# Differential attention with a pooling branch on 8 cores: the first four key tiles in one row, and other places for the Q chain, the scores and the attends

## Chip, cores and metric

One Trainium2 chip, 8 cores, one launch. Each core computes 64 of the 512 rows of the output; the keys are computed by every core for all 512 rows. No core talks to another. The time is that of the slowest core, in microseconds on the device.

## What is computed

```python
def reference(x, norm_w, w_in, ...):            # x [1, 512, 2048], w_in [2048, 6144]
    h = rms_norm(x, norm_w)
    q, k, v, g_a, u_p, g_p = split(h @ w_in)    # 1024 columns each
    # 8 heads, two components of 64 each
    q, k = rope(rms_norm(q, q_norm_w)), rope(rms_norm(k, k_norm_w))
    a = softmax(q0 k0 / 8) - lam * softmax(q1 k1 / 8)
    attn = rms_norm(a @ v, subln_w) * (1 - lam_init)
    pool = (centred means of u_p over 2, 4, 8, 16 rows, less u_p) @ w_pool * pool_scale
    mixed = concat(attn * silu(g_a), pool * silu(g_p))
    return x + mixed @ w_out                    # w_out [2048, 2048]
```

## The kernel before

**Tiles.** All weights come as 130 tiles of 128 x 1024 fp32 (512 KB) in one order, `tile_order` (L40). Kinds: K (16 tiles, the keys' weights), Q (own queries), P (the pool's gate), U (pool input), G (the attention's gate), W (`w_pool`), V, and O and A (`w_out`). Tile 0 of the order is K0, and "tile n" is the n-th. K tiles go in four rounds of four: a round computes two heads of keys, K0 to K3 those of round 0. A K tile is 24 matmuls of 512 columns (`k_tile`, L356): weights and x are each split into a high part and a rest, and three of the four products are taken. Round 0 also waits for the halves of x as they are made. All other tiles up to K15 are "own tiles": four matmuls against the core's own 64 rows (`own_tile` L393, `pool_tile`, `weight_tile`). `between` says how many own tiles stand behind each K tile. Before: K0 Q0 K1 Q1 K2 Q2 K3 Q3 K4, then five own tiles, K5 (tile 14), five, K6 (20), five, K7 (26), four, K8 (31), four, K9 (36) and so on. `at(T, j)` is the tile j places behind KT.

**Slots.** Tile n lands in one of ten raw slots, n mod 10, up to ten tiles past K15; later tiles also use 16 slots, `e_raw`, which lie where x's halves were and are free only when K15 is done. `load_tile` (L273) waits until the slot's last tile was used: for a K tile until its rest is made (`w_lo_ready`), for any other until TensorE is done with it (`w_used`). SP issues all loads, one after the other, each behind its wait.

**ScalarE and VectorE** each have their work written out by hand, and run it strictly in that order. ScalarE: `split_hi(T)` (L648, casts K tile T, waits for its landing and for K tile T-2), `split_xt` and `square_xt` (L661, L666) for x, `copy_own` (L683, copies the finished Q or other sums to `stack`), `q_square` and `q_norm` (L696), `k_square` (L714), `k_log`, `k_exp`, `k_high` (L728), `square_halo` (L672), `rstd` (L678), `softmax`, `at_high`. VectorE: `split_lo(T)` (L900), `split_xt` and `add_squares` (L911, L916), `k_copy` (L1018), `k_means` (L1025), `k_root`, `k_norm`, `k_partner`, `k_cos`, `k_sin`, `k_rotated`, `k_low` (L1055), `q_means`, `q_newton`, `q_scale`, `q_rotate`, `q_low` (L1007), `row_max`, `combine_rows`, `at_scale`, `at_low`. The chain of a round of keys is: copy out of PSUM, square, sums over 64 rows on TensorE (`key_sum`, L432), means, logarithm and exponential, a Newton step, norm, rotation, high part and rest. Then `score` (L438), the softmax, and `attend` (L447) of each head.

**TensorE** runs the tiles in order; `tasks(n)` (L547) says which small pieces run behind tile n: `sum_x` (sums of squares of x), `turn_q` (L468, turns the queries; waits for `copy_own`), `sum_q` (L473, waits for `q_square`), `key_sum` (waits for `k_square`), `score` (waits for `q_low` and `k_low`), `attend` (waits for `combine_rows`).

**x.** 16 blocks of 128 x 512 (256 KB) come by `load_xt` (L288) into 8 slots, each free again when its rest, its square and the own rows' part (GpSimd) are made. `square_xt` writes a ring of `X_SLOTS` squares, and `add_squares` adds them up.

The lines that hold ScalarE's casts and copies back:

```python
            def split_hi(T):
                n = at(T)
                act.wait_ge(*raw_landed(n))
                if T >= SPLIT:
                    act.wait_ge(w_used, at(T - SPLIT) + 1)
                nc.scalar.copy(w_hi[:, T % SPLIT, :], raw_tile(n)).then_inc(w_hi_ready, 1)
```

Of the kernel before, what the change touches and what calls it, by code (L numbers as in the profile page):

```python
# [6 lines left out]
F32R = mybir.dt.float32r  # L7
# [4 lines left out]
P = 128  # L12
CORES = 8
D = 2048
SEQ = 512
HD = 64
H = 8
# [22 lines left out]
def tile_order():  # L40

    own = [("Q", k) for k in range(KT)] + [("P", k) for k in range(KT)] + [("U", k) for k in range(KT)]
    own += [("G", k) for k in range(3)] + [("W", 0), ("W", 1)] + [("G", k) for k in range(3, KT)]
    pool_out = [("O", s, half) for half in range(2) for s in range(H)]
    between = [1, 1, 1, 1] + [5, 5, 5] + [4] * 9
    order = []
    for T in range(K_TILES):
        order.append(("K", T))
        order += own[:between[T]]
        own = own[between[T]:]  # L50
    order += own + pool_out[:10]
    order += [("V", k) for k in range(KT)]
    order += pool_out[10:]
    order += [("A", h, half) for half in range(2) for h in range(H)]
    return order
# [9 lines left out]
RAW, E_SLOTS, SPLIT = 10, 16, 2  # L65
E0 = LAST_K + RAW
X_AFTER = {}
D_SLOTS, XT_SLOTS, X_SLOTS, Z_SLOTS, XS_LOADS = 4, 8, 3, 4, 4


def slot_of(n):
# [20 lines left out]
def hybrid_rows(nc, t):  # L92
    with ExitStack() as ctx:
# [8 lines left out]
        def fixed(name, shape, dt=F32, at=None):  # L102
            size = 4
            for n in shape[1:]:
                size *= n
            size = -(-size // 32) * 32
            offset = place[0] if at is None else at
            if at is None:
                place[0] += size
                assert place[0] <= end, (name, place[0])  # L110
            return nc.alloc_sbuf_tensor_at(name, shape, dt, offset=offset), offset
# [10 lines left out]
        xt_raw, _ = fixed("xt_raw", [P, XT_SLOTS, SEQ], at=d_at)  # L122
        xs_raw, _ = fixed("xs_raw", [P, KT, ST, P], at=w_at)
        own_h, _ = fixed("own_h", [P, KT, OWN])
        at_hi, _ = fixed("at_hi", [P, ST, H, OWN], F32R)
        at_lo, at_lo_at = fixed("at_lo", [P, ST, H, OWN], F32R)
        at_scaled_sb, _ = fixed("at_scaled_sb", [P, ST, H, OWN], at=at_lo_at)
        x_acc, _ = fixed("x_acc", [P, SEQ], at=at_lo_at)
        x_sq, _ = fixed("x_sq", [P, X_SLOTS, SEQ], at=at_lo_at + SEQ * 4)
        x_own, _ = fixed("x_own", [P, A])  # L130
        stack, _ = fixed("stack", [P, 2, NB])
        sq, chain_at = fixed("sq", [P, 2, SEQ])
# [100 lines left out]
        def at(T, j=0):  # L233

            return K_AT[T] + j
# [4 lines left out]
        def raw_landed(n):  # L240

            return raw_in[SLOT[n]], 16 * len([m for m in range(1, n + 1) if SLOT[m] == SLOT[n]])

        def splits(T):

            return T + K_STEPS
# [25 lines left out]
        def _(sp):  # L272
            def load_tile(n):  # L273
                before = [m for m in range(n) if SLOT[m] == SLOT[n]]
                if before and ORDER[before[-1]][0] == "K":
                    sp.wait_ge(w_lo_ready, splits(ORDER[before[-1]][1]))
                elif before:
                    sp.wait_ge(w_used, before[-1] + 1)
                elif n >= E0:
                    sp.wait_ge(w_used, LAST_K + 1)  # L280
                sp.dma_start(raw_tile(n), t["w_tiles"][n]).then_inc(raw_in[SLOT[n]], 16)
# [20 lines left out]
            for k in range(K_STEPS):  # L302
                load_xt(k)
                load_piece(k)
            load_tile(1)
            sp.dma_start(lam[:, :, :], t["lam"]).then_inc(lam_in, 16)
            for k in range(K_STEPS, KT):
                load_xt(k)
                if k % K_STEPS == 0:
                    load_tile(at(k // K_STEPS))  # L310
                if k % K_STEPS == 1:
                    load_tile(at(k // K_STEPS, 1))
            sp.dma_start(consts[:, 0:C_COS], t["consts"][:, 0:C_COS]).then_inc(consts_in, 16)
            for n in range(at(4), STEPS):
                load_tile(n)
                if n == at(4, 2):
                    sp.dma_start(consts[:, C_COS:], t["consts"][:, C_COS:]).then_inc(consts_in, 16)
                if n == at(5):
                    sp.wait_ge(xt_lo_ready, KT)
                    sp.wait_ge(x_squared, KT)  # L320
                    sp.wait_ge(own_h_ready, KT)
                    sp.dma_start(halo[0:HROWS, :], t["x_halo"]).then_inc(halo_in, 16)
                if n == E0 + 12:
                    load_xs(0)
                if n == V_AT[0]:
                    load_xs(1)
                if n == V_AT[2]:
                    load_xs(2)
                if n == V_AT[4]:
                    load_xs(3)  # L330
                if n == V_AT[8]:
                    sp.dma_start(x_own[:, :], t["x_own"]).then_inc(x_own_in, 16)
# [6 lines left out]
        def _(pe):  # L339
# [206 lines left out]

            def tasks(n):  # L547

                if n == at(3, 1):
                    sum_x()  # L550
                if n == at(4, 1):
                    key_sum(0)
                    key_sum(1)
                if n == at(6, 2):
                    turn_q()
                if n == at(6, 4):
                    sum_q()
                if n == at(7, 3):
                    key_sum(2)
                    key_sum(3)  # L560
                if n == at(8, 1):
                    score(0)
                    score(1)
                if n == at(8, 4):
                    attend(0)
                    attend(1)
                if n == at(9, 2):
                    score(2)
                    score(3)
                if n == at(9, 3):  # L570
                    band(0)
                if n == at(10, 0):
                    attend(2)
                    attend(3)
                if n == at(10, 1):
# [63 lines left out]
        def _(act):  # L639
# [161 lines left out]

            act.wait_ge(vecs_in, 16)
            act.wait_ge(eps_set, 1)
            for k in range(KT):
                split_xt(k)
                if k < K_STEPS:
                    split_piece(k)
                if k % K_STEPS == 3 and k + 1 < KT:
                    split_hi(k // K_STEPS + 1)
                square_xt(k)  # L810
                if k == 8:
                    lambdas()
            split_hi(4)
            k_square(0)
            rstd(slice(0, NS), 1)
            split_hi(5)
            split_hi(6)
            k_log(0)
            k_exp()
            k_high(0)  # L820
            split_hi(7)
            copy_own(Q_BANK, 0, AT["Q", KT - 1], 0)
            split_hi(8)
            square_halo()
            q_square()
            q_norm()
            rstd(slice(ST, ST + 1), 2)
            k_square(1)
            split_hi(9)
            q_high()  # L830
            k_log(1)
            k_exp()
            softmax(0)
            softmax(1)
            k_high(1)
            at_high(0)
            at_high(1)
            split_hi(10)
            softmax(2)
            softmax(3)  # L840
            d_scale(0)
            at_high(2)
            at_high(3)
            split_hi(11)
            copy_own(GP_BANK, 1, AT["P", KT - 1], 0)
            d_scale(1)
            d_scale(2)
# [42 lines left out]
        def _(dve):  # L890
# [231 lines left out]
            dve.wait_ge(vecs_in, 16)  # L1122
            chain(nc.vector.memset(small[:, :], 1.0))
            nc.vector.memset(eps_t, EPS).then_inc(eps_set, 1)
            for k in range(KT):
                split_xt(k)
                if k < K_STEPS:
                    split_piece(k)
                if k % K_STEPS == 3 and k + 1 < KT:
                    split_lo(k // K_STEPS + 1)  # L1130
                if k >= 2:
                    add_squares(k - 1)
                if k == 7:
                    lam_sums()
            add_squares(KT - 1)
            split_lo(4)
            k_copy(0)
            x_means()
            eps_means()
            split_lo(5)  # L1140
            tables()
            k_means(0)
            split_lo(6)
            scaled_ident()
            k_root(0)
            k_norm(0)
            k_partner()
            k_cos()
            k_sin()
            k_rotated()  # L1150
            k_low(0)
            lam_sign()
            split_lo(7)
            split_lo(8)
            halo_mean()
            q_means()
            scaled_band()
            q_newton()
            q_scale()
            k_copy(1)  # L1160
            q_rotate()
            split_lo(9)
            q_low()
            k_means(1)
            k_root(1)
            k_norm(1)
            row_max(0)
            row_max(1)
            k_partner()
            combine_rows(0)  # L1170
            combine_rows(1)
            k_cos()
            k_sin()
            k_rotated()
# [2 lines left out]
            k_low(1)  # L1177
            at_low(0)
            at_low(1)
            split_lo(10)  # L1180
            row_max(2)
            row_max(3)
            combine_rows(2)
# [2 lines left out]
            at_scale(3)  # L1186
            at_low(2)
            at_low(3)
            split_lo(11)
            scale_gate()  # L1190
            split_lo(12)
            k_copy(2)
# [149 lines left out]
```

## Time and profile before

| what | us |
|---|---|
| median of 3 runs (lowest, highest) | 324.21 (323.86, 324.39) |
| the profiled execution's own time | 321.36 |
| its span, slowest core (core 5) | 319.6 |
| spans of the other cores | 310.2 to 315.7 |
| TensorE busy, weight loads, VectorE, ScalarE, GpSimd | 296.2, 182.6, 142.8, 102.4, 16.1 |
| moved by DMA | 79.59 MB, 249 GB/s over the span |

"Busy" counts an engine's instructions from first to last of an overlapping row, so that TensorE at 93% is not at its peak. Times in the rows below are microseconds from the start of the span of core 5, unless a core is named.

### The profile page before, as it was taken

How to read it: one execution, taken by the hardware profiler on the slowest of the kernel's cores; microseconds unless marked ns; L12 is line 12 of the kernel's file. 1: busy time of each engine (PE TensorE's matmuls, PEld its weight loads, DVE VectorE, ACT ScalarE, POOL GpSimd, SP SyncE). 2: the span in 40 equal slices, each digit the busy share in tenths (PEclk: the TensorE clock that was granted, in tenths of full speed). 3: DMA queues.
4: the chain of work that ended last, by engine and by line, in shares of the span. 5: the costliest groups of instructions: out<-in, count | busy, mean ns of one | idle time of the engine just before them, and what ended most of it. 6: DMA issues, size and time to landing. Idle time of an engine off the chain costs nothing.

```text
span 319.6 us, 3864 instructions; the slowest of 8 cores (310.2 to 319.6 us)
## 1 busy us (share of the span) xinstructions
PE 296.2 (93%) x1500; PEld 182.6 (57%) x1500; DVE 142.8 (45%) x214; ACT 102.4 (32%) x160; POOL 16.1 (5%) x23
## 2 busy tenths in 40 slices
PE   3979999994899799999999999978799999999996
PEld 2557674563446466675765864324277777777331
DVE  1489914287395952315673203773133333331100
ACT  3597511415543132374343112323411111110200
POOL 3265200000000000000000000000000000000000
PEclk9979999997999889999999999999699999999999
DMA  6999999995657828375485686999999999999001
GB/s 158 306 333 322 314 291 315 332 327 218 233 147 227 246 87 250 135 255 186 161 266 178 199 231 189 295 344 332 344 348 343 297 332 344 338 339 310 25 22 44
DMA packets 23153, 79.59 MB, mean 249 GB/s; under 512 B 2704, under 2 KB 3344, under 8 KB 22544
## 3 DMA queue, kind: packets, MB, share of 16 engines
q1 hardware_dynamic: 23136, 79.36, 76.7%
q8 instruction: 12, 0.20, 0.3%
q14 instruction: 5, 0.04, 0.0%
HBM read 78.82 MB, written 0.52 MB: 248 GB/s over the span
## 4 chain that ended last, share of the span: by engine, by line
PE 73%; DMA 12%; DVE 7%; ACT 4%; SPq 2%; issue 1%; DVEq 0%; ACTq 0%
PE ps L341 73%; DMA e_raw<-in_w_tiles 7%; DMA raw<-in_w_tiles 5%; SPq L293 1%; ACT halo_sq L675 1%; SPq L286 1%; DVE sq L1029 0%; DVE q_lo L1011 0%; DVE rot L1044 0%; DVE rot L983 0%; DVE kn L1040 0%; DVE kn L1022 0%; DVE g L984 0%; DVE small L1062 0%; ACT w_hi L653 0%
## 5 line engine op out<-in xcount | busy, mean ns | idle before, releaser
L341 PE MATMUL ps<-xt_hi,w_hi 128*128 128x512 f32 x128 | 43.8, 425 | 7.2 <-ACT w_hi L659 4.5
L341 PE MATMUL ps<-xt_lo,w_hi 128*128 128x512 f32 x128 | 41.6, 407 | 0.1
L341 PE MATMUL ps<-raw,own_h 128*64 128x512 f32 x168 | 41.6, 612 | 0.0
L341 PE MATMUL ps<-xt_hi,w_lo 128*128 128x512 f32 x128 | 41.0, 402 | 0.0
L341 PEld LDWEIGHTS ps<-xt_hi,w_hi 128*128 128x128 f32 x128 | 24.0, 199 | 20.6 <-issue 11.3
L1114 DVE TENSOR_SCALAR z_st<-ps,vecs 128x512 f32<-128x512 f32 x16 | 12.0, 751 | 47.7 <-PE ps L341 47.7
L902 DVE TENSOR_TENSOR w_lo<-raw,w_hi 128x1024 fp32r<-128x1024 f32 x15 | 18.4, 1223 | 30.4 <-ACT w_hi L653 30.4
L341 PEld LDWEIGHTS ps<-xt_lo,w_hi 128*128 128x128 f32 x128 | 25.2, 198 | 6.4 <-DVE xt_lo L913 0.8
L341 PEld LDWEIGHTS ps<-xt_hi,w_lo 128*128 128x128 f32 x128 | 25.2, 197 | 5.7
L341 PE MATMUL ps<-at_hi,xs_hi 128*128 128x512 f32 x64 | 27.5, 430 | 0.0
L782 ACT CAST xs_hi<-xs_raw 128x512 fp32r<-128x512 f32 x16 | 9.8, 620 | 50.2 <-PE ps L341 49.1
L341 PE MATMUL ps<-at_lo,xs_hi 128*128 128x512 f32 x64 | 25.8, 403 | 0.0
L653 ACT CAST w_hi<-raw 128x1024 fp32r<-128x1024 f32 x15 | 15.7, 1048 | 23.7 <-DMA raw<-in_w_tiles 23.7
L341 PEld LDWEIGHTS ps<-raw,own_h 128*64 128x64 f32 x168 | 10.4, 139 | 19.6 <-issue 18.7
L341 PE MATMUL ps<-e_raw,gate_t 128*64 128x512 f32 x64 | 17.3, 651 | 3.3 <-DMA e_raw<-in_w_tiles 3.2
L341 PE MATMUL ps<-at_hi,xs_lo 128*128 128x512 f32 x64 | 17.1, 389 | 0.0
L341 PE MATMUL ps<-raw,d_whole 128*64 128x256 f32 x128 | 16.5, 389 | 0.0
L341 PEld LDWEIGHTS ps<-at_hi,xs_hi 128*128 128x128 f32 x64 | 12.5, 196 | 6.2 <-DVE z_st L1114 2.4
L268 POOL TENSOR_SCALAR own_h<-xt_raw,vecs 128x64 f32<-128x64 f32 x16 | 13.9, 874 | 17.2 <-DMA xt_raw<-in_x_cols 17.1
L913 DVE SCALAR_TENSOR_TENSOR xt_lo<-xt_raw,vecs,xt_hi 128x512 fp32r<-128x512 f32 x16 | 12.0, 753 | 4.6 <-ACT xt_hi L663 4.6
L341 PEld LDWEIGHTS ps<-at_lo,xs_hi 128*128 128x128 f32 x64 | 12.6, 197 | 2.3
L341 PEld LDWEIGHTS ps<-at_hi,xs_lo 128*128 128x128 f32 x64 | 12.0, 188 | 2.5
(143 smaller groups left out, 340.0 us busy)
## 6 DMA issues: line engine op xcount, KB each, us to landing
raw<-in_w_tiles SPq DMA_DIRECT2D x95, 512.0 KB, 8.9
e_raw<-in_w_tiles SPq DMA_DIRECT2D x34, 512.0 KB, 18.2
xt_raw<-in_x_cols SPq DMA_DIRECT2D x16, 256.0 KB, 9.1
xs_raw<-in_x_slices SPq DMA_DIRECT2D x4, 1024.0 KB, 22.6
halo<-in_x_halo SPq DMA_DIRECT2D x1, 640.0 KB, 15.7
raw<-in_w_first SPq DMA_DIRECT2D x4, 128.0 KB, 5.8
consts<-in_consts SPq DMA_DIRECT2D x1, 512.0 KB, 14.9
x_own<-in_x_own SPq DMA_DIRECT2D x1, 512.0 KB, 22.5
```

Of the source, the lines that this page charges most:

```text
L268: nc.gpsimd.tensor_scalar(own_h[:, k, :], xt_raw[:, k % XT_SLOTS, 0:OWN], nw[:, k:k + 1], None, ALU.mult).then_inc(own_h_ready, 1)
L286: sp.dma_start(raw[:, 0, cols], t["w_first"][i]).then_inc(piece_in[i], 16)
L293: sp.dma_start(xt_raw[:, k % XT_SLOTS, :], t["x_cols"][k]).then_inc(xt_in[k % XT_SLOTS], 16)
L341: return nc.tensor.matmul(dst, lhs, rhs, start=start, stop=stop, skip_group_check=True)
L653: nc.scalar.copy(w_hi[:, T % SPLIT, :], raw_tile(n)).then_inc(w_hi_ready, 1)
L675: nc.scalar.activation(halo_sq[0:HROWS, :], halo[0:HROWS, :], ACT.Square, accum_out=ss[0:HROWS, ST:ST + 1]).then_inc(halo_squared, 1)
L782: nc.scalar.copy(xs_hi[:, k % 2], xs_raw[:, k]).then_inc(xs_hi_ready, 1)
L902: tt(w_lo[:, T % SPLIT, :], raw_tile(at(T)), w_hi[:, T % SPLIT, :].bitcast(F32), ALU.subtract).then_inc(w_lo_ready, 1)
L913: stt(out=xt_lo[:, k, :], in0=xt_raw[:, k % XT_SLOTS, :], scalar=nw[:, k:k + 1], in1=xt_hi[:, k, :].bitcast(F32), op0=ALU.mult, op1=ALU.su ...
L1114: ts(z_st[:, k % Z_SLOTS], turned_bank(Z_BANK[k % 2]), nw[:, k:k + 1], None, ALU.mult).then_inc(z_ready, 1)
```

## The change

The tile order puts K0 to K3 in one row, K4 is tile 6, K5 tile 12, K6 18, K7 24, K8 30, and from K9 (tile 36) on the order is as before. Squares of x are made and added with a lag, in a ring of seven that starts where `at_hi` will be. SP loads in the new order. Pieces in `tasks` and the hand-written orders of ScalarE and VectorE move; no instruction of arithmetic is added or taken out.

```diff
-    between = [1, 1, 1, 1] + [5, 5, 5] + [4] * 9
+    between = [0, 0, 0, 2] + [5] * 5 + [4] * 7
...
-D_SLOTS, XT_SLOTS, X_SLOTS, Z_SLOTS, XS_LOADS = 4, 8, 3, 4, 4
+D_SLOTS, XT_SLOTS, X_SLOTS, Z_SLOTS, XS_LOADS = 4, 8, 7, 4, 4
...
-        x_acc, _ = fixed("x_acc", [P, SEQ], at=at_lo_at)
-        x_sq, _ = fixed("x_sq", [P, X_SLOTS, SEQ], at=at_lo_at + SEQ * 4)
+        x_acc, _ = fixed("x_acc", [P, SEQ], at=at_hi_at)
+        x_sq, _ = fixed("x_sq", [P, X_SLOTS, SEQ], at=at_hi_at + SEQ * 4)
...
+        def squares_by(k):
+            return 3 * (k + 1) // 4 if k else 1
+        def adds_by(k):
+            return max(min(3 * k // 5, squares_by(k - 1) - 1), 0)
...
-            load_tile(1)
-            sp.dma_start(lam[:, :, :], t["lam"]).then_inc(lam_in, 16)
+            load_tile(at(1))
             for k in range(K_STEPS, KT):
                 load_xt(k)
-                if k % K_STEPS == 0:
-                    load_tile(at(k // K_STEPS))
-                if k % K_STEPS == 1:
-                    load_tile(at(k // K_STEPS, 1))
+                if k == 6:
+                    load_tile(at(2))
+                if k == 10:
+                    load_tile(at(3))
+            load_tile(at(3, 1))
+            load_tile(at(4))
+            sp.dma_start(lam[:, :, :], t["lam"]).then_inc(lam_in, 16)
+            load_tile(at(3, 2))
             sp.dma_start(consts[:, 0:C_COS], t["consts"][:, 0:C_COS]).then_inc(consts_in, 16)
-            for n in range(at(4), STEPS):
+            for n in range(at(4, 1), STEPS):
...
-                if n == at(3, 1):
+                if n == at(4):
                     sum_x()
...
-                if n == at(6, 2):
+                if n == at(6, 5):
                     turn_q()
-                if n == at(6, 4):
+                if n == at(7):
                     sum_q()
-                if n == at(7, 3):
+                if n == at(7, 4):
                     key_sum(2)
                     key_sum(3)
-                if n == at(8, 1):
+                if n == at(8, 4):
                     score(0)
                     score(1)
-                if n == at(8, 4):
+                if n == at(9):
                     attend(0)
                     attend(1)
-                if n == at(9, 2):
+                if n == at(9, 4):
                     score(2)
                     score(3)
...
-                if n == at(10, 0):
+                if n == at(10, 1):
                     attend(2)
                     attend(3)
...
             split_hi(4)
             k_square(0)
+            split_hi(5)
+            lambdas()
             rstd(slice(0, NS), 1)
-            split_hi(5)
             split_hi(6)
             k_log(0)
             k_exp()
+            split_hi(7)
             k_high(0)
-            split_hi(7)
+            square_halo()
+            split_hi(8)
             copy_own(Q_BANK, 0, AT["Q", KT - 1], 0)
-            split_hi(8)
-            square_halo()
             q_square()
+            split_hi(9)
+            k_square(1)
             q_norm()
             rstd(slice(ST, ST + 1), 2)
-            k_square(1)
-            split_hi(9)
+            k_log(1)
             q_high()
-            k_log(1)
             k_exp()
+            split_hi(10)
             softmax(0)
             softmax(1)
             k_high(1)
             at_high(0)
             at_high(1)
-            split_hi(10)
+            split_hi(11)
+            d_scale(0)
             softmax(2)
```

In ScalarE's loop over x the squares made by step k are `squares_by(k)`, the rest follow the loop. VectorE's order changes likewise: the sums of squares lag by `adds_by(k)`, `k_copy(0)` comes before `split_lo(4)` and the last sums; then `split_lo(5)`, `k_means(0)`, `scaled_ident`, `tables`, `split_lo(6)`, the chain of round 0 with `split_lo(7)` between `k_sin` and `k_rotated`; `halo_mean`, `split_lo(8)`, `k_copy(1)`, `q_means`, `split_lo(9)`, `q_newton`, `q_scale`, `scaled_band`, `k_means(1)`, `q_rotate`, `q_low`, `split_lo(10)`, `k_root(1)`, `row_max(0)`, `row_max(1)`, `k_norm(1)`, `combine_rows(0)`, `combine_rows(1)`, then the rotation of round 1, `at_scale`, `k_low(1)`, `at_low`, `split_lo(11)`, `row_max(2)`.

## Rows read from the trace of the kernel before

**Rows 1.** Core view, the slowest core: span, granted clock.
```profile
core 5: 319.6 us, clock 0.973
```

**Rows 2.** Busy time by stretch, core 5; last three: granted clock, DMA share, GB/s.
```profile
40.00:76.00 36.00, 31.88 (x138) 18.49 (x138) 17.04 (x26) 8.96 (x11) 0.00 (x0) 1.00 1.01 319
...
120.00:200.00 80.00, 80.00 (x426) 52.48 (x424) 29.20 (x41) 29.08 (x48) 0.00 (x0) 1.00 0.64 205
```

**Rows 3.** Waits, whole run: who, for whom, us in total, times, longest.
```profile
PE ps L341 <- DVE combine L1069: 1.6, 1, 1.6
...
PE ps L341 <- ACT q_chain L700: 1.3, 1, 1.3
```

**Rows 4.** Timeline, 60 to 80 us: start, duration, engine, line, operation, idle before.
```profile
60.54 1.04 ACT L653 CAST w_hi<-raw 128x1024 fp32r<-128x1024 f32 x1 [9.85 <-DMA raw<-in_w_tiles]
...
64.75 1.23 DVE L983 SCALAR_TENSOR_TENSOR rot<-rot,sq 128x1024 f32<-128x1024 f32 x1 [0.91 <-ACT rot L726]
...
73.69 1.05 ACT L732 CAST k_hi<-kn 128x1024 fp32r<-128x1024 f32 x1 [8.96 <-DVE kn L1053]
...
75.59 0.58 ACT L688 COPY stack<-ps 128x512 f32<-128x512 f32 x1
...
76.22 2.08 PE L341 MATMUL ps<-ident_r,stack 128*128 128x128 f32 x8 [4.33 <-ACT stack L688]
...
78.74 1.91 ACT L675 ACTIVATE halo_sq<-halo 80x2048 f32<-80x2048 f32 x1
```

**Rows 5.** Timeline, 18 to 64 us: first round, sum_x, K5 and five own tiles.
```profile
18.10 1.19 PE L341 MATMUL ps<-xt_hi,w_hi 128*128 128x512 f32 x2 [2.76 <-ACT xt_hi L663]
...
26.65 0.80 DVE L913 SCALAR_TENSOR_TENSOR xt_lo<-xt_raw,vecs,xt_hi 128x512 fp32r<-128x512 f32 x1
...
27.97 0.74 DVE L913 SCALAR_TENSOR_TENSOR xt_lo<-xt_raw,vecs,xt_hi 128x512 fp32r<-128x512 f32 x1
...
39.90 1.12 PE L341 MATMUL ps<-x_acc,ones 128*128 128x512 f32 x2
...
41.95 0.73 PE L341 MATMUL ps<-xt_hi,w_hi 128*128 128x512 f32 x2
...
54.13 0.74 PE L341 MATMUL ps<-xt_hi,w_hi 128*128 128x512 f32 x2
...
59.83 4.51 PE L341 MATMUL ps<-raw,own_h 128*64 128x512 f32 x20
```

**Rows 6.** Weight loads at 40.0 to 40.4 (tiles 17, 18), then tile 30's.
```profile
L281 SPq DMA_DIRECT2D raw<-in_w_tiles x2: 328/406/484, 40.0 to 40.4; - x2
...
DMA to landing us min/median/max: 16.0/16.5/16.9
...
L281 SPq DMA_DIRECT2D raw<-in_w_tiles x1: 1701/1701/1701, 64.8 to 64.8; - x1
...
DMA to landing us min/median/max: 11.3/11.3/11.3
```

**Rows 7.** Loads of tiles 35 and 36; all loads (fastest first); tile 38.
```profile
L281 SPq DMA_DIRECT2D raw<-in_w_tiles x2: 327/372/416, 84.2 to 84.6; - x2
...
DMA to landing us min/median/max: 4.2/4.9/5.6
...
DMA to landing us min/median/max: 3.2/11.2/23.3
...
DMA to landing us min/median/max: 7.1/7.1/7.1
```

**Rows 8.** Timeline, 91 to 118 us: keys' squares and sums, K9, tile 37.
```profile
91.46 1.06 ACT L716 ACTIVATE sq<-kn 128x1024 f32<-128x1024 f32 x1 [5.27 <-DVE kn L1022]
...
92.66 1.95 PE L341 MATMUL ps<-sq,consts 128*128 128x512 f32 x4
...
110.05 1.15 PE L341 MATMUL ps<-xt_hi,w_hi 128*128 128x512 f32 x2
...
117.29 1.94 PE L341 MATMUL ps<-raw,own_h 128*64 128x512 f32 x8
```

More of the change, by code:

```diff
@@ L124, in hybrid_rows @@
         own_h, _ = fixed("own_h", [P, KT, OWN])
-        at_hi, _ = fixed("at_hi", [P, ST, H, OWN], F32R)
+        at_hi, at_hi_at = fixed("at_hi", [P, ST, H, OWN], F32R)
         at_lo, at_lo_at = fixed("at_lo", [P, ST, H, OWN], F32R)
         at_scaled_sb, _ = fixed("at_scaled_sb", [P, ST, H, OWN], at=at_lo_at)
-        x_acc, _ = fixed("x_acc", [P, SEQ], at=at_lo_at)
-        x_sq, _ = fixed("x_sq", [P, X_SLOTS, SEQ], at=at_lo_at + SEQ * 4)
+        x_acc, _ = fixed("x_acc", [P, SEQ], at=at_hi_at)
+        x_sq, _ = fixed("x_sq", [P, X_SLOTS, SEQ], at=at_hi_at + SEQ * 4)
         x_own, _ = fixed("x_own", [P, A])
@@ L803, in _ @@
             act.wait_ge(eps_set, 1)
+            squares = 0
             for k in range(KT):
@@ L809, in _ @@
                     split_hi(k // K_STEPS + 1)
+                while squares < squares_by(k):
+                    square_xt(squares)
+                    squares += 1
+            for k in range(squares, KT):
                 square_xt(k)
-                if k == 8:
-                    lambdas()
             split_hi(4)
             k_square(0)
+            split_hi(5)
+            lambdas()
             rstd(slice(0, NS), 1)
-            split_hi(5)
             split_hi(6)
@@ L837, in _ @@
             at_high(1)
-            split_hi(10)
+            split_hi(11)
+            d_scale(0)
             softmax(2)
             softmax(3)
-            d_scale(0)
             at_high(2)
             at_high(3)
-            split_hi(11)
             copy_own(GP_BANK, 1, AT["P", KT - 1], 0)
@@ L1124, in _ @@
             nc.vector.memset(eps_t, EPS).then_inc(eps_set, 1)
+            adds = 1
             for k in range(KT):
@@ L1130, in _ @@
                     split_lo(k // K_STEPS + 1)
[L1131 to L1135, printed above, removed]
+                while adds <= adds_by(k):
+                    add_squares(adds)
+                    adds += 1
+            add_squares(adds)
+            k_copy(0)
             split_lo(4)
-            k_copy(0)
+            for k in range(adds + 1, KT):
+                add_squares(k)
+            lam_sums()
             x_means()
@@ L1140, in _ @@
             split_lo(5)
+            k_means(0)
+            scaled_ident()
             tables()
-            k_means(0)
             split_lo(6)
-            scaled_ident()
             k_root(0)
@@ L1149, in _ @@
             k_sin()
+            split_lo(7)
             k_rotated()
@@ L1152, in _ @@
             lam_sign()
-            split_lo(7)
+            halo_mean()
             split_lo(8)
-            halo_mean()
+            k_copy(1)
             q_means()
-            scaled_band()
+            split_lo(9)
             q_newton()
             q_scale()
-            k_copy(1)
+            scaled_band()
+            k_means(1)
             q_rotate()
-            split_lo(9)
             q_low()
-            k_means(1)
+            split_lo(10)
             k_root(1)
-            k_norm(1)
             row_max(0)
             row_max(1)
-            k_partner()
+            k_norm(1)
             combine_rows(0)
             combine_rows(1)
+            k_partner()
             k_cos()
@@ L1179, in _ @@
             at_low(1)
-            split_lo(10)
+            split_lo(11)
             row_max(2)
@@ L1188, in _ @@
             at_low(3)
-            split_lo(11)
             scale_gate()
```

## Prediction

> **What bounds the kernel now.** First the core view [rows 1]: the slowest core is core 5, and all that follows is read on it. Then the stretches [rows 2]: from 120 to 200 us TensorE shows 80.00 of 80 us busy, so time lost before 120 us is not made up there. Behind K15 the e_raw loads are released by K15 itself, so that the tail shifts with it: a loss by 120 us reaches the end one for one. From 40 to 76 us the DMA engines show a share of 1.01 at 319 GB/s: the transfers are the limit there, though TensorE still seems busy. Later the ten raw slots are full, and a load waits for TensorE to give one back. Third the waits [rows 3]: TensorE waits 1.3 us for the squares of Q and 1.6 us for `combine`; the longest is 4.33 us for `stack`, the copied Q sums [rows 4]. ScalarE works in the order in which it is written, so a cast that waits for a tile holds all that stands behind it. The timeline [rows 4] shows it: K6's tile is cast at 60.54 after 9.85 us of waiting, the logarithm of the keys' means follows it, VectorE's norm and rotation (from 64.75) end in k_high at 73.69, and only then come split_hi(7), the copy of Q at 75.59 and the turn on TensorE at 76.22.
>
> **First round.** Tiles 0 to 3 are now the four K tiles. K1's load is issued at the same place and K1 is wanted first, so the wait for it (2.76 us ahead of 18.10 [rows 5]) mostly goes. VectorE sets the pace: from one half of x past a sum of squares to the next half is 26.65 to 27.97, 1.3 us for a k [rows 5] (about half each), against 6 matmuls of 0.23 us, 1.37 us, on TensorE (a K tile, 24 of them, is 5.7 us with its gap: 54.13 to 59.83). With three of four squares and nine of fifteen sums in the loop, VectorE has from 13.4 us 12 halves at 0.65, 3 split_lo at 1.15 and 8 sums at 0.62, 16.2 us, and its last half ends at about 29.6; K3 is over at 31.7. With Q0, Q1, K4 (5.5 us) and sum_x (39.90 to 41.95, 2.0 us [rows 5]), TensorE is at 41.5 us where it was at 41.95 without K4 and with Q2 and Q3: ahead by 5.5 - 1.8 + 0.4 = 4.1 us. The squares and sums put off (4 by 0.53, 6 by 0.62) lie beside K4. A split_lo takes as long as the sum and half together, less 0.1. The moves of the lambda sums (0.6 us) and its load (128 KB) cost nothing: the x sums cover them; without that cover, 1 us.
>
> **Where this lead goes: the queue of transfers.** SP's transfers land in their order while the queue is full. In the new order tile 18 is K6 and tile 30 is K8; by tile 15 both orders have moved the same bytes (x, lambdas, constants, halo, n+1 tiles). So K6 lands when tile 18 landed before: 40.4 + 16.9 = 57.3 us [rows 6], 3.2 us ahead of the old K6. K8 lands when tile 30 did: 64.8 + 11.3 = 76.1 us, 1.7 us ahead of the old K8. K7 falls between, at 67 to 68.5. A faster TensorE moves no byte.
> ScalarE now: split_hi(6) 57.3 to 58.4, three passes of 1.1 us (each as long as the square of that size, 1.06 [rows 8]) to 61.7; VectorE's chain to the sine, which is 64.75 to 73.69 less the last sum of 1.25, or 7.7 us [rows 4], to 69.4, split_lo(7) 1.2, the sum 1.25: 71.9. Then k_high 73.0, square_halo (2.0 with its read-out, from 78.74 [rows 4]) 75.0, split_hi(8), which waits for K8, 76.1 to 77.15, copy_own 77.7. That is the turn of Q. TensorE stands there with tile 23 done at about 68.8 (K5 48.2, K6 58.5, five tiles in 4.51 [rows 5]): a wait of 9 us instead of 4.3. Turn at 77.7 against 76.22 with one own tile more done (0.9): **0.6 us behind**; the 4.1 us are gone.
>
> **Q chain and second key sum.** After the turn come K7 without a pause (79.8 to 85.6), sum_q to 86.7, which no longer waits (-1.3 us), P1, P2 to 88.6. In the new ScalarE order split_hi(9) stands ahead of k_square(1). K9 is tile 36, its slot (36 mod 10) is that of tile 26, P2, so its load is issued at 88.6 at the earliest, 0.9 us behind that of tile 35. Tile 36's landing before took 5.6 us from issue, 0.4 us behind another; the fastest of the kernel took 3.2, tile 38 in a burst 7.1 [rows 7]. I take 4.6, nearer to the fastest, since only one transfer is ahead: 93.2; cast 1.05, square 1.06 [rows 4, 8]: 95.3. key_sum(2) is asked for after P4, at 90.4: **a wait of 4.9 us** (3.5 to 7.4) where before there was none, since k_square(1) stood ahead of split_hi(9) [rows 8]. Behind that cast q_norm, the root of the halo and k_log(1) are queued on ScalarE, and q_newton on VectorE.
> Then: sums and P5 to 99.8 (slow matmuls +1.5 us), K8 to 105.8, tile 31's end at 106.7 releases K10's load, landed at 110.0; split_hi(10) to 111.1, split_lo(10) 112.3, k_root 2.5, row_max 1.25, k_norm 1.25, two combines 0.75: 118.05. K9 is over at 117.8, so the attends hardly wait (-1.4), and K9 no longer runs its first five pairs at 1.05 to 1.15 us (-2.2) [rows 8]. Attends to 120.0. Tile 37 started at 117.29: **2.8 us behind**. TensorE's own account, 117.29 - 76.22 = 41.07 less tile 23 and what is gone, plus the new wait and its slow pairs, 41.07 - 0.9 - 1.3 - 1.4 - 2.2 + 4.9 + 1.7 = 41.9 from 77.7, gives 119.6.
> score(2) comes after tile 40, at 123.6. It wants k_low(1): from 118.05 partner, cosine, sine, sum 5.1, k_high and k_low 2.3, that is 125.4: **1.8 us more** (0 to 2.5). Behind it attend(2) has K10's 5.5 us in front of it, enough for split_lo(11), maxima and combines (4.5 us); from there the orders of tiles agree and the old spare time covers the rest.
> Sum: 0.6 + 2.2 + 1.8 = 4.6, taken as **+4.5 us**: the profiled execution 321.36 becomes 325.9; the runs' median is 2.85 us above that execution, so 324.21 becomes **328.7**.
>
> **Rivals.** (A) The lead survives, faster: the queue drains quicker, at 330 instead of 319 GB/s. Then K6 lands at 57.3 x 319/330 = 55.4 and K8 at 73.6; the chain behind K6 (57.3 to 75.0, 17.7 us) ends at 73.1, the turn starts at 75.2, 2.5 us sooner; with K9 in 4.1 us (-0.5) and the slow pairs after the second wait (-1.5) and the score's wait gone (-1.8) the sum is 4.5 - 6.3 = -1.8, 322.4. For it: 3% is little, and the order of small loads is new. Against it: a share of 1.01 over 36 us, in which nothing was left to gain by asking sooner. (B) First round at half clock: TensorE now waits a little at every k. Twelve k by 2.55 us from 14.5 end K3 at 45 instead of 31.7; the turn is reached at 82 instead of 77.7: +4.3, together 333. The row: after a wait the first pair at 18.10 took 1.19 where the same pair takes 0.74 at 54.13 [rows 5]. The Trainium skill, "TensorE: Matmul & The Clock Gate", section "HAM oscillation — how this bites in real kernels", tells of a kernel whose matmuls between two waits were shorter than the waits and which so started each tile at half clock; here 1.37 us of matmuls stand beside 1.3 us between halves, so that by this rule the clock would hold. (C) The waits come out smaller, a tie: turn 1.1 earlier (its other limit, the halo square, ends at 75.0), K9 in 4.1, no score wait, half the loss of clock: 4.5 - 1.1 - 0.5 - 1.8 - 0.8 = 0.3, 324.5. (D) A burst of all cores' loads makes K9 take 7.1 us: +2.5, 331.2. That the first round gains nothing would change nothing, since the 9 us wait stands in front of the turn.
>
> **Chances.** Forecast 0.60, A 0.18, B 0.08, C 0.08, D 0.06. Some 0.2%, 0.65 us, can be told apart. Slower: 0.60 + 0.08 + 0.06 = 0.74; within 0.2%: 0.08; faster: 0.18. The range, 322.9 to 332.5, leaves out half of A, B's upper part and little else.
>
> **What would show it.** Right: K3 over near 32 us at full clock; the copy of Q right behind split_hi(8); a TensorE wait of 8 to 10 us for `stack`, one of 4 to 6 us for the keys' squares with ScalarE waiting for K9's transfer; tile 37 near 120 us; 120 to 200 us full of matmuls. Wrong: K8's cast well ahead of 75 us, k_square(1) done before P4, or a hole behind 120 us that isn't there now.

## Result, and the profile after

The changed kernel takes 331.61 us (median of 4 runs, 330.17 to 332.97), the kernel before 324.03 (322.37 to 324.39) on the same chip: a ratio of 1.0243 [1.018, 1.0307], **7.6 us slower** where 4.5 were forecast, inside the range. Times are medians of all runs of a series, while ratios leave out the few slow ones, so that a ratio can differ a little from the quotient of the medians. The profiled execution of the changed kernel took 330.63 us, 1.0 below its median. That of before, 321.36, was a quick one, 2.7 below the 324.03. So the two profiles differ by 9.3, 1.7 more than the medians. Rows of before are those of core 5; core 0 is the slowest now. Core view of after:

```profile
core 0: 328.8 us, clock 0.943
...
core 5: 322.6 us, clock 0.948
```

Waits in the changed kernel, core 0 (who, for whom, us in total, times, longest):

```profile
ACT w_hi L664 <- DMA raw<-in_w_tiles: 49.5, 8, 14.4
...
PE ps L352 <- ACT stack L699: 7.5, 1, 7.5
...
PE ps L352 <- ACT sq L727: 6.4, 1, 6.4
```

Of TensorE's two (PE), [rows 4] had the one for `stack` at 4.33 us, and the one for the keys' squares did not exist [rows 8]. ScalarE's wait for tiles is where both come from. The timeline of core 0 shows them one after the other:

```profile
61.02 1.04 ACT L664 CAST w_hi<-raw 128x1024 fp32r<-128x1024 f32 x1 [9.86 <-DMA raw<-in_w_tiles]
...
75.27 1.04 ACT L743 CAST k_hi<-kn 128x1024 fp32r<-128x1024 f32 x1 [3.72 <-DVE kn L1068]
...
76.22 1.91 ACT L686 ACTIVATE halo_sq<-halo 80x2048 f32<-80x2048 f32 x1
...
80.31 1.04 ACT L664 CAST w_hi<-raw 128x1024 fp32r<-128x1024 f32 x1 [2.09 <-DMA raw<-in_w_tiles]
81.26 0.58 ACT L699 COPY stack<-ps 128x512 f32<-128x512 f32 x1
...
81.89 2.08 PE L352 MATMUL ps<-ident_r,stack 128*128 128x128 f32 x8 [7.48 <-ACT stack L699]
...
83.62 1.20 PE L352 MATMUL ps<-xt_hi,w_hi 128*128 128x512 f32 x2
84.62 1.05 PE L352 MATMUL ps<-xt_lo,w_hi 128*128 128x512 f32 x2
...
99.71 1.04 ACT L664 CAST w_hi<-raw 128x1024 fp32r<-128x1024 f32 x1 [14.37 <-DMA raw<-in_w_tiles]
100.66 1.05 ACT L727 ACTIVATE sq<-kn 128x1024 f32<-128x1024 f32 x1
...
101.85 3.75 PE L352 MATMUL ps<-sq,consts 128*128 128x512 f32 x4 [6.45 <-ACT sq L727]
...
126.11 1.97 PE L352 MATMUL ps<-combine,probs 128*128 128x64 f32 x16 [0.99 <-DVE combine L1084]
...
128.01 2.77 PE L352 MATMUL ps<-raw,own_h 128*64 128x512 f32 x6
```

The copy of Q, a piece of 0.58 us whose data had been ready since the end of Q's sums, stands behind the cast of K8, which waited for its tile until 80.31. The squares of the second round, 1.05 us of work, stand behind K9's cast, which waited 14.37 us. Each time TensorE restarts slowly: after the first wait, pairs of 1.05 to 1.20 us, with a granted clock of 0.64 from 75 to 90 us; after the second the four key sums took 3.75 us for the 1.95 of [rows 8]. The row at 128.01 is tile 37, at 117.29 in [rows 8].

The same points, by the start of their matmuls; the columns of all cores are medians over the eight:

| us from the span's start | before, core 5 | said | after, core 5 | before, all | after, all |
|---|---|---|---|---|---|
| turn of Q | 76.22 | 77.7 | 80.69 | 75.7 | 80.6 |
| second key sum | 92.66 | 95.3 | 99.86 | 92.8 | 100.2 |
| tile 37 | 117.29 | 120.0 | 125.32 | 116.5 | 126.1 |
| last matmuls of K15 | 193.1 | +4.6 | 201.7 | 192.3 | 202.5 |
| end of the span | 319.6 | | 322.6 | 314.9 | 325.2 |

From tile 37 on the distance between the two kernels stays: 9.6, 10.2, 10.3 us in the medians. Core 5 was the slowest of before by its tail (126.4 us behind K15, against 121.7 in the middle core); with 120.9 now it ends only 3.0 us later. That the result (7.6) lies below the middle core's loss (10.3) is mostly the quick execution of before: its middle core took 314.9 us, where in the other executions of that kernel on record the middle core takes about 317.4.

The transfers of weights on core 5, each a load of one tile: K6 (issued at 49.2), K8 (71.6), K9 (92.0):

```profile
L289 SPq DMA_DIRECT2D raw<-in_w_tiles x1: 328/328/328, 49.2 to 49.2; - x1
...
DMA to landing us min/median/max: 10.4/10.4/10.4
...
L289 SPq DMA_DIRECT2D raw<-in_w_tiles x1: 328/328/328, 71.6 to 71.6; - x1
...
DMA to landing us min/median/max: 7.4/7.4/7.4
...
L289 SPq DMA_DIRECT2D raw<-in_w_tiles x1: 327/327/327, 92.0 to 92.0; - x1
...
DMA to landing us min/median/max: 5.7/5.7/5.7
```

K6 lands at 59.6 and K8 at 79.0, where tiles 18 and 30 of before landed at 57.3 and 76.1 [rows 6]. The stretches say where the bytes went missing; core 5 of after, the columns of [rows 2]:

```profile
20.00:30.00 10.00, 10.00 (x44) 8.27 (x43) 10.00 (x15) 9.55 (x17) 8.03 (x7) 0.93 0.90 248
40.00:76.00 36.00, 34.76 (x142) 18.62 (x140) 19.74 (x31) 8.71 (x11) 0.00 (x0) 0.90 1.01 315
```

and the first of them in the kernel before:

```profile
20.00:30.00 10.00, 10.00 (x41) 7.31 (x40) 9.95 (x16) 7.89 (x14) 7.33 (x7) 0.93 1.00 324
```

From 40 to 76 us both are at a share of 1.01, but from 20 to 30 us the changed kernel moves 248 GB/s instead of 324: 76 GB/s over 10 us are 0.76 MB, which at 319 GB/s are 2.4 us. K6 is 2.3 us late. (315 against 319 [rows 2] over 36 us adds 0.45 us; K8 is 2.9 late.) In that stretch the queue is thinner. By the DMA issues of 20 to 26 us, in after and then in before, a block of x landed 3.7 us after its issue instead of 9.3, so that few transfers were ahead of it, and the lateness was in the issue (last number: median us to landing):

```profile
xt_raw<-in_x_cols SPq DMA_DIRECT2D x2, 256.0 KB, 3.7
```

```profile
xt_raw<-in_x_cols SPq DMA_DIRECT2D x3, 256.0 KB, 9.3
```

A load of x waits until its slot's last block is cast, squared and taken; the squares now lag by up to a quarter of the loop, and SP, in order, holds the weights' loads behind it. That reading is tried below, and so is how much of the 2.3 and 2.9 us it makes.

### The profile page after: what moved, and what is told of

The parts are those of the page before. It is cut to its first block, busy times and chain, and to the rows that moved or that the text cites. A ratio compares the mean times of both kernels' runs of the same rounds, so it can differ in the third digit from the quotient of the medians.

```text
span 328.8 us, 3867 instructions; the slowest of 8 cores (321.3 to 328.8 us)
## 1 busy us (share of the span) xinstructions
PE 300.6 (91%) x1500; PEld 185.6 (56%) x1500; DVE 143.3 (44%) x214; ACT 102.0 (31%) x160; POOL 18.3 (6%) x23
## 4 chain that ended last, share of the span: by engine, by line
PE 73%; DMA 19%; DVE 3%; ACT 2%; SPq 1%; issue 0%; DVEq 0%
PE ps L352 73%; DMA raw<-in_w_tiles 12%; DMA e_raw<-in_w_tiles 7%; ACT w_hi L664 2%; DVE w_lo L917 1%; SPq L294 1%; SPq L301 1%; DVE small L1077 0%; DVE g L999 0%; DVE rot L998 0%; DVE kn L1055 0%; ACT sq L727 0%; DVE pool_gate L1116 0%; DVE attn_gate L1118 0%; ACT pool_gate L805 0%
## 5 line engine op out<-in xcount | busy, mean ns | idle before, releaser
L352 PE MATMUL ps<-raw,own_h 128*64 128x512 f32 x168 | 43.5, 651 | 0.0
L352 PE MATMUL ps<-xt_hi,w_lo 128*128 128x512 f32 x128 | 42.0, 411 | 0.0
L352 PEld LDWEIGHTS ps<-xt_hi,w_hi 128*128 128x128 f32 x128 | 25.1, 205 | 18.4 <-ACT w_hi L670 5.1
L352 PEld LDWEIGHTS ps<-xt_hi,w_lo 128*128 128x128 f32 x128 | 25.5, 200 | 6.3 <-DVE w_lo L917 0.8
L352 PE MATMUL ps<-at_hi,xs_hi 128*128 128x512 f32 x64 | 26.6, 416 | 0.0
L352 PE MATMUL ps<-at_lo,xs_hi 128*128 128x512 f32 x64 | 25.1, 392 | 0.0
L352 PEld LDWEIGHTS ps<-raw,own_h 128*64 128x64 f32 x168 | 11.5, 145 | 23.2 <-issue 22.6
L276 POOL TENSOR_SCALAR own_h<-xt_raw,vecs 128x64 f32<-128x64 f32 x16 | 16.1, 1017 | 10.2 <-DMA xt_raw<-in_x_cols 10.1
L352 PE MATMUL ps<-sq,consts 128*128 128x512 f32 x16 | 9.6, 731 | 6.4 <-ACT sq L727 6.4
L1037 DVE COPY kn<-ps 128x1024 f32<-128x1024 f32 x4 | 4.9, 1222 | 20.4 <-PE ps L352 20.4
```

The source lines that it names most:

```text
L276: nc.gpsimd.tensor_scalar(own_h[:, k, :], xt_raw[:, k % XT_SLOTS, 0:OWN], nw[:, k:k + 1], None, ALU.mult).then_inc(own_h_ready, 1)
L352: return nc.tensor.matmul(dst, lhs, rhs, start=start, stop=stop, skip_group_check=True)
L1037: nc.vector.tensor_copy(kn[:, :, :], ps[:, K_BANK:K_BANK + 2, :]).then_inc(k_copied, 1)
```

## Experiments

**Theories.** *Order* (mine): each of the two waits is made by a cast of a K tile written ahead of a short piece of work on ScalarE; putting the piece ahead of the cast takes the wait away. *Transfers*: the time is set by the tiles' landings, whatever the order. *Squares*: the lagged squares keep the queue thin. *Clock*: the lower granted clock of the profiled execution (0.943 to 0.957 against 0.973 to 0.989 over the cores, with stretches at 0.81) makes the loss. In each group the kernel before ran on the same chip (medians 322.76, 322.89, 322.76); ratios are to it.

**1. The keys' squares ahead of K9's cast.**

```diff
-            split_hi(9)
             k_square(1)
+            split_hi(9)
             q_norm()
```

> The changed kernel with k_square(1) ahead of split_hi(9) on ScalarE, nothing else. Order theory (a cast that waits for its tile holds what stands behind it): TensorE's wait for the keys' squares, 4.3 to 6.5 us on the eight cores of the changed kernel, falls under 0.5 us. q_norm still stands behind the cast of K9, so the scores of heads 0 and 1 become bound by q_low, which ended 2.6 us ahead of them on core 0: the time falls by 2.5 to 4 us only. Clock theory (the change is slower since the granted clock is lower, 0.94 to 0.96 against 0.97 to 0.99): the time falls by less than 1 us, as the clock fills what is saved.

328.98 us, 1.0187 [1.0102, 1.0272]: 0.5% under the changed kernel by the ratios, which the intervals do not tell from no gain. The key sum's wait is gone, and another stands in its place. Timeline of core 6:

```profile
93.89 1.06 ACT L727 ACTIVATE sq<-kn 128x1024 f32<-128x1024 f32 x1 [6.61 <-DVE kn L1037]
...
96.97 1.98 PE L352 MATMUL ps<-sq,consts 128*128 128x512 f32 x4
...
100.86 1.05 ACT L664 CAST w_hi<-raw 128x1024 fp32r<-128x1024 f32 x1 [5.91 <-DMA raw<-in_w_tiles]
...
111.68 1.26 ACT L722 CAST q_hi<-q_turned 64x512 fp32r<-64x512 f32 x2 [1.28 <-DVE q_turned L1020]
...
112.97 1.41 DVE L1026 TENSOR_TENSOR q_lo<-q_turned,q_hi 64x512 fp32r<-64x512 f32 x2 [1.37 <-ACT q_hi L722]
...
114.47 0.77 PE L352 MATMUL ps<-k_hi,q_hi 128*128 128x512 f32 x1 [5.24 <-issue]
```

The chain of Q (`q_norm`, then `q_newton` and `q_scale` on VectorE) still stands behind K9's cast, so q_low is late and score(0) waits 4.3 to 6.7 us over the cores. ("issue" means that the profile names no releaser; the row of q_lo, which the score needs, ends at 114.38, 0.1 us ahead of it.) The turn's wait is 8.9 to 10.3 us.

**2. The copy and square of Q ahead of K8's cast.**

```diff
             split_hi(7)
+            copy_own(Q_BANK, 0, AT["Q", KT - 1], 0)
             k_high(0)
             square_halo()
+            q_square()
             split_hi(8)
-            copy_own(Q_BANK, 0, AT["Q", KT - 1], 0)
-            q_square()
```

> The changed kernel with copy_own of Q directly behind split_hi(7), ahead of k_high(0), and q_square ahead of split_hi(8). Order theory: the wait for the copied Q sums, 5.6 to 8.0 us, goes to under 1 us, the wait for the keys' squares stays at 4 to 6.5 us, since it hangs on the load of K9 that follows tile 26; time down by 5 to 7 us. Queue theory (the transfers bound this stretch, so that TensorE only waits somewhere else): TensorE then waits for K8's tile, and the time falls by less than 2 us.

323.31 us, 1.0017 [0.9978, 1.0057]: nearly all of the loss is gone. Timeline of core 0:

```profile
71.20 1.05 ACT L664 CAST w_hi<-raw 128x1024 fp32r<-128x1024 f32 x1 [5.94 <-DMA raw<-in_w_tiles]
...
72.15 0.58 ACT L699 COPY stack<-ps 128x512 f32<-128x512 f32 x1
...
72.78 1.16 PE L352 MATMUL ps<-ident_r,stack 128*128 128x128 f32 x8
...
90.19 1.04 ACT L664 CAST w_hi<-raw 128x1024 fp32r<-128x1024 f32 x1 [7.93 <-DMA raw<-in_w_tiles]
91.14 1.05 ACT L727 ACTIVATE sq<-kn 128x1024 f32<-128x1024 f32 x1
...
92.33 3.75 PE L352 MATMUL ps<-sq,consts 128*128 128x512 f32 x4 [8.08 <-ACT sq L727]
```

The turn comes at 72.78 with no wait. The key sum's wait has grown from 6.4 to 8.1 (7.4 to 8.5 over the cores, where 4 to 6.5 were expected), again behind K9's cast.

**3. Both.** 

> Both moves together. Order theory: both waits gone, time down by 9 to 11 us against the changed kernel, 321 to 323 us, at or under the kernel before. Clock theory: granted clock stays at 0.81 in the K tiles from 27 to 37 and 57 to 75 us, and the time stays over 326.

317.90 us, 0.9858 [0.9792, 0.9923]. By their ratios the two moves alone brought 0.5% and 2.2% against the changed kernel, together 3.8%: each time another wait takes up part of what the edit wins, score(0)'s in experiment 1 and the key sum's in experiment 2. score(0) now waits 5.0 to 6.9 us, and the key sum at most 1.5.

**4. The squares of x at once** (all else as in the change).

```diff
-            return 3 * (k + 1) // 4 if k else 1
+            return k + 1
```

> The changed kernel with each square of x made in its own step, squares_by(k) = k + 1; the sums keep their lag. In the changed kernel the loads of x wait for slots that are held by the late squares, and from 20 to 30 us the DMA engines move some 240 GB/s instead of 330. Queue theory: 20 to 30 us is back over 300 GB/s, K6 and K8 land 2 to 3 us sooner, the turn of Q starts 2 to 3 us sooner and the time falls by 2 to 3 us. If the slots are not the cause, the rate stays under 270 GB/s and the time within 1 us.

330.36 us, 1.023 [1.0167, 1.0294]: **no gain that can be told** from the changed kernel. The queue did fill more. The stretch of 20 to 30 us on core 0, here and then in the changed kernel run once more:

```profile
20.00:30.00 10.00, 10.00 (x46) 8.24 (x45) 9.76 (x15) 10.00 (x18) 9.00 (x7) 1.00 0.98 297
```

```profile
20.00:30.00 10.00, 10.00 (x45) 7.96 (x44) 10.00 (x15) 9.80 (x17) 9.63 (x7) 1.00 0.97 242
```

K8 is cast at 78.7 in the middle core, against 80.5 in experiment 1 and 80.3 in the repeat but 79.0 in the first profile of the change. So one execution of each does not settle whether the landings moved; experiments 6, 7, 10 and 11 do, in the table behind them.

**5. The changed kernel once more.** 

> The changed kernel as it is, on the chip of the next three. Its profile had a granted clock of 0.81 from 27 to 37 us, which none of the four before had with the same first round. Order theory: the waits for the copied Q sums (6 to 8 us, or 9 where the clock is full) and for the keys' squares (4 to 6.5 us) are there again, whatever the clock, and the time is 6 to 9 us over the kernel before. Clock theory: if the clock is full from 27 to 37 us, the time is within 3 us of the kernel before.

332.63 us, 1.0272 [1.0167, 1.0377]. Its profile has no such stretch at 0.81 (0.958 to 0.973 over the cores). 27 to 37 us on core 5, in the first profile of the change and in this one:

```profile
27.00:37.00 10.00, 10.00 (x39) 7.29 (x39) 6.38 (x10) 5.30 (x10) 1.34 (x2) 0.81 1.00 295
```

```profile
27.00:37.00 10.00, 9.62 (x42) 6.38 (x41) 8.57 (x13) 6.60 (x11) 2.94 (x3) 1.00 0.99 282
```

At full clock TensorE reached sum_x 1.7 us sooner (41.6 against 43.4 in the middle core) and waited 8.5 to 10.1 instead of 5.6 to 8.0 us at the turn. The wait for the keys' squares is there again, 5.6 to 7.0 us. The time is the same: the theory of the clock falls.

**6. The chain of Q ahead of K9's cast too** (experiment 3 and this).

```diff
-            split_hi(9)
             k_square(1)
             q_norm()
             rstd(slice(ST, ST + 1), 2)
+            split_hi(9)
...
-            split_lo(9)
             q_newton()
             q_scale()
+            split_lo(9)
```

> Both moves, and besides q_norm with the halo's root ahead of split_hi(9) on ScalarE and q_newton with q_scale ahead of split_lo(9) on VectorE. With both moves alone TensorE still waited 5.0 to 6.9 us for q_low at score(0). Order theory: that wait is K9's transfer once more (the cast of K9 stood ahead of q_norm); it falls under 1.5 us, and the time is 3 to 5 us under both moves alone, 2.5 to 3% under the kernel before. If the Q chain's own length is the cause, the wait stays over 3 us and the time within 2 us of both moves alone.

314.35 us, 0.9728 [0.9687, 0.9769]. Timeline of core 2, the slowest:

```profile
83.90 1.06 ACT L727 ACTIVATE sq<-kn 128x1024 f32<-128x1024 f32 x1 [2.42 <-DVE kn L1037]
...
85.10 1.96 PE L352 MATMUL ps<-sq,consts 128*128 128x512 f32 x4 [1.35 <-ACT sq L727]
...
90.58 1.05 ACT L664 CAST w_hi<-raw 128x1024 fp32r<-128x1024 f32 x1 [3.45 <-DMA raw<-in_w_tiles]
91.73 1.23 DVE L917 TENSOR_TENSOR w_lo<-raw,w_hi 128x1024 fp32r<-128x1024 f32 x1 [1.99 <-ACT w_hi L664]
...
97.79 1.25 ACT L722 CAST q_hi<-q_turned 64x512 fp32r<-64x512 f32 x2 [1.28 <-DVE q_turned L1020]
```

The key sums come at 85.10 instead of some 100. The wait of score(0) is 1.6 to 3.3 us, where under 1.5 was expected: VectorE's `k_means(1)` and `q_rotate` still stand behind K9's rest (91.73), which waits for K9's cast, and `q_high` (97.79) waits for them. K8 is cast at 80.3 in the middle core, as in the repeat of the changed kernel, while the time is some 5% lower. So the theory of the transfers falls too: the landings are the same, and the order makes the difference.

**7. Experiment 6 with the squares at once.** 

> The same and besides each square of x in its own step. Queue theory: with no wait left that hides it, the fuller queue from 20 to 30 us shows where TensorE waits for K5's and K6's casts (0.7 to 2.2 us each in the runs above): those waits go and the time falls by another 1 to 2 us. If the x sums or ScalarE's longer loop eat it up, no change within 1 us.

312.66 us, 0.9675 [0.9611, 0.9739]; K8 is cast at 77.5 in the middle core instead of 80.3.

**8. The kernel before with only its copy and square of Q moved ahead of casts.**

```diff
             k_exp()
+            copy_own(Q_BANK, 0, AT["Q", KT - 1], 0)
             k_high(0)
             split_hi(7)
-            copy_own(Q_BANK, 0, AT["Q", KT - 1], 0)
+            q_square()
             split_hi(8)
             square_halo()
-            q_square()
```

> The kernel before with copy_own of Q ahead of k_high(0) and q_square ahead of split_hi(8): its own copy of the same wait (2.1 to 5.1 us on the eight cores, then 0.8 to 3.0 us for Q's squares). Order theory: both go to under 1 us, time down by 4 to 5 us against the kernel before. What then still lies between it and the changed kernel with all moves is what the new first round and the places are worth: by the queue theory 0 to 3 us.

318.81 us, 0.9881 [0.9822, 0.9939]. The turn waits 0.7 us instead of 2.1 to 5.1; 1.4 to 4.6 us come back at the second key sum.

**9. The same kernel with `q_norm`, `q_means`, `q_newton` and `q_scale` ahead of K8's cast and rest as well.** 

> The kernel before with copy_own of Q ahead of k_high(0), and q_square and q_norm ahead of split_hi(8) on ScalarE, q_means, q_newton and q_scale ahead of split_lo(8) on VectorE: as much of the moves as the old first round takes. The old copy-first kernel still waited 1.4 to 4.6 us for the keys' squares, since k_copy(1) stood behind q_newton and that behind K8's cast. Order theory: this wait goes under 1 us and the time falls by 2 to 3 us against that kernel, to 2 to 2.3% under the kernel before. The distance from here to the changed kernel with all moves is what the new first round with its places gives once nothing hides it: by the queue theory under 1% with late squares, some 1 to 1.5% with squares at once.

319.74 us, 0.9893 [0.9849, 0.9937]: **a miss**, no better than experiment 8. The key sum's wait did shrink, to at most 1.6 us, but the waits of over 0.7 us for q_chain, key sum and combine add up to the same, some 4.7 us in the middle core in both.

**10, 11. Kernels 6 and 7 again, in longer series.** 

> The changed kernel with all moves and late squares, beside the one above on one chip. As before, 2.5 to 3% under the kernel before.

> The changed kernel with all moves and squares at once. Queue theory: 0.3 to 0.7% under the one with late squares, the loads of K6 and K8 landing 2 us sooner. If the first difference (314.35 to 312.66) was chance, none.

313.82 us, 0.9725 [0.9695, 0.9756], and 312.01 us, 0.9672 [0.9635, 0.9709]. The squares at once bring 0.5% in both series; the intervals overlap in both, in the second by little. The last kernel is the fastest: 3.3% under the kernel before.

The landings of tiles 18 and 30 (K6 and K8 in the new order; middle core, us), and the rate from 20 to 30 us over the cores, in the profiles of all kernels:

| | tile 18 | tile 30 | GB/s |
|---|---|---|---|
| the kernel before | 57.1 | 76.2 | 324 to 339 |
| old order, experiments 8, 9 | 58.5, 58.4 | 77.7, 77.7 | 316 to 331 |
| new order, squares late (change, 1, 2, 3, 5, 6, 10) | 59.7 to 61.3 | 79.0 to 80.8 | 204 to 278 |
| new order, squares at once (4, 7, 11) | 59.4, 58.4, 58.5 | 78.6, 77.5, 77.8 | 287 to 326 |

In experiments 7 and 11 the new order lands both tiles when the old order of 8 and 9 does. The late squares cost some 2 us there (the middle of the seven is 60.6 and 80.3). A further 1.3 to 1.5 us against the profile of before is not the change's: experiments 8 and 9 have the first round of before, and land the tiles that much later than its one profiled execution did. Why experiment 4 lies between is not known.

## Why the prediction was right in its kind and short in its size

**Both waits stood where it put them.** The copy of Q was the last behind K8's cast (turn's wait said 9 us, measured 5.6 to 8.0 in one execution and 8.5 to 10.1 in another), the squares behind K9's (4.9 said, 4.3 to 6.5 and 5.6 to 7.0). Experiments 1 to 3 and 6 show the cause: the pieces moved ahead of the casts, with the same tiles and the same arithmetic, turn 2.4% slower into 2.7% faster.

**The step that failed is the one under "Where this lead goes": "by tile 15 both orders have moved the same bytes", with a queue that stays full.** From 20 to 30 us it was not: 248 GB/s for 324, 2.4 us of transfer. K6 came 2.3 us and K8 2.9 us later than said on core 5, and the turn 3.0 us later (80.7 for 77.7). The steps were costed from the full queue of the 40 to 76 us stretch [rows 2]; the stretch before it was not looked at for what the lagged squares do to x's slots. The lag itself was read only for VectorE. That the squares thin the queue and delay both tiles by some 2 us is shown (the table behind experiments 10 and 11). The rest is that the landings of one quick execution, 57.3 and 76.1, were taken over as they stood: the same order lands these tiles 1.3 to 1.5 us later in experiments 8 and 9. How the 2.3 and 2.9 us of these two single profiles split between the two is not fixed. With the squares at once "the same bytes" holds, in experiments 7 and 11.

**K9's load** took 5.7 us for the 4.6 assumed, and the wait on core 5 was 6.2 us for 4.9. From the turn to the key sum the sum gave 17.6 us, the rows 19.2; from there to tile 37 24.7 and 25.5. Together with the turn that is 3.0 + 1.6 + 0.8 = 5.4 us of the 5.3 by which tile 37 is late against the forecast. **score(2)** was over-costed: between tile 37 and the end of K15 the loss grew by 0.6 us, not 1.8. On core 5 the loss by K15's end is 8.6 us for 4.6.

**Why only 2.9 us more in the result:** the profiled execution was 4.7 us over its forecast (330.63 for 325.9). But 2.85 us had been added for the distance to the median, which was 1.0 in the new profile. That the total landed inside the range is luck: the terms before 120 us were too small and this one too large, and with 1.0 in its place the range would have ended at 330.65, under the measured 331.61. The forecast also shifted core 5 whole, with a tail of 126.4 us that was 120.9 in the next execution; core 0 is the slowest now.

**First round.** K3 was over at about 34.8 us on core 0 (31.7 said) and sum_x came at 43.3 on core 5, where its start would be 39.5 by the forecast; in the repeat, at full clock on this core, it was 41.5, so about half of the miss is clock; what makes the other half was not tried. It cost nothing, as the turn waits anyway: in the repeat TensorE came sooner and waited longer.

**The rivals.** A (the lead survives) failed on the row it named: 315 GB/s for the 330 it needed. A lead does survive once the pieces stand ahead of the casts, though not by A's way: tile 37 starts at 108.2 in experiment 11 against 116.5 before, 8.3 us ahead, while tile 30 lands at 77.8 against 76.2. B (half clock through the first round) did not happen, only a short stretch of it on some cores: 0.66 on core 5 from 15 to 20 us and 0.50 on core 6 from 19 to 22, with 0.81 to 1.00 behind it. Its 82 us for the turn is nearly what core 0 shows, from another cause. C needed a turn at 76.6. D had the right direction for K9: 5.7 us lies between the forecast's 4.6 and its 7.1.

**Where the change's worth went.** Its tile order and places together are better than the old ones: experiments 8 and 9 give the old order some of the same moves (0.988, 0.989), the new one with its pieces in place gets 0.9725, and 0.967 with the squares at once. The tile order was not tried apart from the other places that came with it, nor the old order with further placements.

## To carry to other kernels

A short piece of work that another engine waits for should not be written behind an instruction that waits for a transfer, on an engine that runs in order; list for each such instruction when its tile lands, and what stands behind it. When one such wait is removed, look for the next one in the same list before judging the edit: here the moves alone brought 0.5% (within the noise) and 2.2%, both 3.8%, and with the chain of Q moved too 5.0%. "The queue is full" has to be read for each stretch, and a work order that frees buffers later is a change to the queue. And landing times taken from one profile carry that execution's luck: here 1.3 to 1.5 us.

## Not expected of the hardware

In the first profile of the change the granted clock was 0.81 to 0.83 from about 27 to 37 us on all cores and 0.81 again for most of 60 to 75, with stretches at 1.00 between. Matmul pairs of a K tile then followed each other every 0.525 us instead of 0.455. The repeat shows 1.00 in the same work from 27 to 37 (the two rows in experiment 5). It is neither of the clock's two levels, 1.2 and 2.4 GHz. The Trainium skill, "TensorE: Matmul & The Clock Gate", section "Seeing it yourself", tells of a peak-current limit that takes a die to 13/16 of its clock once three of its cores run dense matmuls, and holds it while the load lasts. The value agrees (0.81); that it holds does not: from 120 to 200 us, with TensorE busy for 79.15 of 80 us, the row of core 5 has 1.00:

```profile
120.00:200.00 80.00, 79.15 (x425) 53.79 (x424) 37.24 (x56) 29.45 (x52) 0.00 (x0) 1.00 0.64 204
```

What it costs here cannot be read from the time, because the wait at the turn covers it.
